# Expert activations: three 192-column matmuls a chunk into one sum, in place of one of 384 and one of 192

### What does this kernel compute?

```python
def peer_ffn(h, w_pq, sub_keys_1, sub_keys_2, w_u, w_v):
    ...
    experts = e1 * PEER_KEYS + e2
    gates = jax.nn.softmax(sc, axis=-1).astype(h.dtype)
    ...
    def expert_block(args):
        hb, ib, gb = args
        u = jnp.take(w_u, ib, axis=0)
        a = jnp.einsum('td,tkd->tk', hb, u)
        c = gb * jax.nn.gelu(a)
        vv = jnp.take(w_v, ib, axis=0)
        return jnp.einsum('tk,tkd->td', c, vv)
```

### Which lines change?

The long matmul is cut in two, so that all three products of a chunk add into the same 192 columns of the bank, and no halves are left to add. The gelu reads the bank itself and writes `CTS`; TensorE waits for the gelu of the item two before. For the last two items of the first quarter VectorE copies the sums out (`take_sums`) and the gelu works on the copy. `ps` is PSUM, `QTR` is 32, `SD` 192, `KC` 16, `P` 128, `RAW` 4.

```diff
 # TensorE, activations(i, s, q)
             pe.wait_ge(lo_done, 4 * i + (u_first[q] + s + 1))
-            pe.wait_ge(sums_done, 4 * i + (q * QTR + s + 1))
-            both_parts = ps[:, s % 2, 0:2 * SD].rearrange("p (n t) -> p n t", n=2)
-            for k0 in range(0, KC, 2):
-                for k in (k0, k0 + 1):
-                    pe.matmul(both_parts, hi_e[:, e % 3, k * P:(k + 1) * P], hT[:, k, :, 0:SD], start=(k == 0),
-                              stop=False, skip_group_check=True)
-                for k in (k0, k0 + 1):
-                    mm = pe.matmul(ps[:, s % 2, 0:SD], lo_e[:, e % 5, k * P:(k + 1) * P], hT_hi[:, k, 0:SD],
-                                   start=False, stop=(k == KC - 1), skip_group_check=True)
+            n = q * QTR + 4 * i + s
+            if QTR <= n < QTR + 2:
+                pe.wait_ge(sums_done, n - QTR + 1)
+            else:
+                pe.wait_ge(gelu_done, n + 1)
+            o = ps[:, s % 2, 0:SD]
+            for k in range(KC):
+                wh, wl = hi_e[:, e % 3, k * P:(k + 1) * P], lo_e[:, e % 5, k * P:(k + 1) * P]
+                pe.matmul(o, wh, hT_hi[:, k, 0:SD], start=(k == 0), stop=False)
+                pe.matmul(o, wh, hT_lo[:, k, 0:SD], start=False, stop=False)
+                mm = pe.matmul(o, wl, hT_hi[:, k, 0:SD], start=False, stop=(k == KC - 1))
             mm.then_inc(item_used, 1)
 # TensorE, outputs(...), before the first output of a quarter
-                    pe.wait_ge(sums_done, 2 + QTR * (q + 2))
+                    pe.wait_ge(gelu_done, 2 + QTR * (q + 2))
 # ScalarE, activate(i, s, q)
-            c = CTS[q % 2][:, bass.ds(4 * i + s, 1)].rearrange("p a t -> p (a t)")
-            act.wait_ge(sums_done, 4 * i + (q * QTR + s + 3))
-            act.activation(c, c, ACT.Gelu_apprx_tanh).then_inc(gelu_done, 1)
+            c, a = CTS[q % 2][:, 4 * i + s], ps[:, s % 2, 0:SD]
+            if q == 0 and 4 * i + s >= QTR - 2:
+                act.wait_ge(sums_done, s - 1)
+                a = c
+            else:
+                act.wait_ge(item_used, u_first[q] + 4 * i + s + 1)
+            act.activation(c, a, ACT.Gelu_apprx_tanh).then_inc(gelu_done, 1)
 # VectorE
-        def add_halves(i, s, q):
-
-            dve.wait_ge(item_used, 4 * i + (u_first[q] + s + 1))
-            dve.tensor_reduce(CTS[q % 2][:, bass.ds(4 * i + s, 1)].rearrange("p a t -> p (a t)"),
-                              ps[:, s % 2, 0:2 * SD].rearrange("p (n t) -> p t n", n=2), AX, ALU.add
-                              ).then_inc(sums_done, 1)
+        def take_sums(s):
+
+            dve.wait_ge(item_used, u_first[0] + QTR - RAW + s + 1)
+            dve.tensor_copy(CTS[0][:, QTR - RAW + s], ps[:, s % 2, 0:SD]).then_inc(sums_done, 1)
...
-        add_halves(LOOPS - 1, 2, 0)
-        add_halves(LOOPS - 1, 3, 0)
+        take_sums(RAW - 2)
+        take_sums(RAW - 1)
```

More of the change, by code:

```diff
@@ L2969, in _ @@
         take_scores(3)
-        dve.drain().then_inc(sums_done, 2)
         st.meet()
@@ L2989, in _ @@
                 spent += next(choosing, SPARE)
-            add_halves(n // 4, n % 4, 0)
             u_split(n // 4, n % 4, 0)
@@ L3090, in weave @@
                     low_c(0, 1, 0)
-                add_halves(i, s, 1)
                 u_split(i, s, 1)
@@ L3103, in u_part @@
                     low_c(0, 1, q - 1)
-                add_halves(i, s, q)
                 u_split(i, s, q)
```

### Where does the old version spend its time?

The page is one execution under the profiler, slowest core; times in us unless marked ns, Lnnn a source line. Parts: engine busy times, 40 slices in busy tenths (PEclk is TensorE's granted clock), DMA queues, the critical chain, the costliest instruction groups (busy, mean ns, idle before and its releaser), DMA issues.

```text
span 2844.0 us, 36698 instructions
## 1 busy us (share of the span) xinstructions
PE 2735.5 (96%) x15058; PEld 2399.4 (84%) x15058; DVE 2115.7 (74%) x2731; ACT 1321.1 (46%) x1494; POOL 230.8 (8%) x141
## 2 busy tenths in 40 slices
PE   7999978999999899999989999999999999999998
PEld 6888868778888788887879999998789978998886
DVE  4655767565668655456546899987989998999898
ACT  4544454445443444334554344554444444454444
POOL 0000000000000000000000000000211111123352
PEclk9999999899999999999999999999999999999999
DMA  6555544235545345544544566768999999999997
GB/s 245 179 209 175 185 158 164 95 135 170 183 152 192 109 173 180 185 166 148 180 156 158 206 213 226 243 240 347 401 391 382 378 424 376 380 362 397 398 403 283
DMA packets 113110, 693.09 MB, mean 244 GB/s; under 512 B 12904, under 2 KB 25952, under 8 KB 34416
## 3 DMA queue, kind: packets, MB, share of 16 engines
q1 hardware_dynamic: 73152, 522.03, 50.0%
q0 software_dynamic: 18832, 136.88, 12.0%
q10 hardware_dynamic: 20960, 31.84, 3.1%
HBM read 676.45 MB, written 13.63 MB: 243 GB/s over the span
## 4 chain that ended last, share of the span: by engine, by line
PE 76%; DVE 13%; ACT 5%; DMA 2%; ACTq 2%; issue 1%; DVEq 0%
PE ps L809 10%; PE ps L811 10%; PE ps L810 10%; PE ps L1270 7%; DVE lo_e L2173 5%; PE ps L1273 4%; PE ps L1310 4%; PE ps L1311 3%; PE ps L1312 3%; PE ps L1316 3%; PE ps L1315 3%; PE ps L867 3%; PE ps L869 3%; PE ps L868 3%; ACT hi_e L1409 2%; DMA raw_e<-in_w_v 2%
## 5 line engine op out<-in xcount | busy, mean ns | idle before, releaser
L2176 DVE TENSOR_TENSOR w_lo<-raw,w_hi 128x2048 fp32r<-128x2048 f32 (+3 forms) x244 | 541.3, 2228 | 308.9 <-ACT w_hi L1412 304.0
L1409 ACT ACTIVATE hi_e<-raw_e 128x2048 fp32r<-128x2048 f32 x256 | 489.4, 1913 | 320.9 <-DMA raw_e<-in_w_v 170.0
L2173 DVE TENSOR_TENSOR lo_e<-raw_e,hi_e 128x2048 fp32r<-128x2048 f32 x256 | 586.1, 2289 | 60.1 <-ACT hi_e L1409 57.5
L1412 ACT ACTIVATE w_hi<-raw 128x2048 fp32r<-128x2048 f32 (+3 forms) x244 | 452.6, 1869 | 329.8 <-DMA raw<-in_w_in_2.0 93.5
L1270 PE MATMUL ps<-hT,hi_e 128*128 128x384 f32 x2048 | 552.8, 351 | 9.1 <-DVE lo_e L2173 6.4
L809 PE MATMUL ps<-w_hi,hT 128*128 128x512 f32 (+3 forms) x1344 | 519.4, 386 | 12.1 <-DVE w_lo L2176 11.6
L811 PE MATMUL ps<-w_hi,hT 128*128 128x512 f32 (+3 forms) x1344 | 512.6, 381 | 0.0
L810 PE MATMUL ps<-w_lo,hT 128*128 128x512 f32 (+3 forms) x1344 | 512.1, 381 | 0.0
L1273 PEld LDWEIGHTS ps<-hT,lo_e 128*128 128x128 f32 x2048 | 370.5, 188 | 0.0
L1273 PE MATMUL ps<-hT,lo_e 128*128 128x192 f32 x2048 | 370.2, 262 | 0.0
L1270 PEld LDWEIGHTS ps<-hT,hi_e 128*128 128x128 f32 x2048 | 310.1, 191 | 13.2 <-DVE lo_e L2173 9.3
(11 more groups left out here) (339 smaller groups left out, 4195.6 us busy)
## 6 DMA issues: line engine op xcount, KB each, us to landing
raw_e<-in_w_u_t SPq DMA_DIRECT2D x128, 1024.0 KB, 6.3
raw_e<-in_w_v SPq DMA_DIRECT2D x128, 1024.0 KB, 9.2
raw<-in_w_in_2.0 SPq DMA_DIRECT2D x32, 1024.0 KB, 4.7
raw<-in_odd_w.0 SPq DMA_DIRECT2D x20, 1024.0 KB, 4.7
raw<-in_even_w.3608 SPq DMA_DIRECT2D x16, 1024.0 KB, 4.8
raw<-in_w_out.0 SPq DMA_DIRECT2D x16, 1024.0 KB, 4.9
raw<-in_w_out.1 SPq DMA_DIRECT2D x16, 1024.0 KB, 4.8
raw<-in_w_out_2.0 SPq DMA_DIRECT2D x16, 1024.0 KB, 4.7
```

Source lines behind the costliest of these rows:

```text
L1409: act.activation(hi_e[:, e % 3], raw_e[:, e % 5], ACT.Copy).then_inc(hi_done, 1)
L1412: act.activation(w_hi[:, s, 0:size], raw[:, s, 0:size], ACT.Copy).then_inc(hi_done, 1)
L2173: dve.tensor_tensor(lo_e[:, e % 5], raw_e[:, e % 5], hi_e[:, e % 3].bitcast(F32), ALU.subtract).then_inc(lo_done, 1)
L2176: dve.tensor_tensor(w_lo[:, s, 0:size], raw[:, s, 0:size], w_hi[:, s, 0:size].bitcast(F32), ALU.subtract).then_inc(lo_done, 1)
```

### How long did it take before?

| | before |
|---|---|
| time, median of 3 runs | 2848.08 us |
| profiled execution: its span | 2844.0 us |
| TensorE busy | 2735.5 us (96%) |
| VectorE busy | 2115.7 us (74%) |
| ScalarE busy | 1321.1 us (46%) |
| DMA | 693.09 MB, mean 244 GB/s |
| granted TensorE clock in the stages from 1550 to 2750 us | 1.00 |
| adding the halves, VectorE | 128 x 0.551 us (median) |
| gelu, ScalarE | 128 x 0.364 us |

### What did the forecast say?

The prediction took TensorE's time for a chunk of weights as the bound in the four U stages. It summed 2848 + 16 (three matmuls a chunk) - 5 (fewer waits) = 2859 us, with a range of 2838 to 2874 us.

### Did it help?

New time over old: 1.0297, so slower.

| | before | after |
|---|---|---|
| time, median | 2848.12 us (4 runs) | 2933.32 us (4 runs, 2932.59 to 2935.03) |
| ratio | | 1.0297, 95% interval 1.0284 to 1.0309 |
| span of the profiled execution | 2844.0 us | 2930.8 us |
| matmuls in the U stages | 4096 | 6144 |
| VectorE busy | 2115.7 us | 2063.2 us |

What follows compares the result with a forecast made beforehand.

Steps and rivals of the forecast that it cites:

- the likelier side: Whole kernel: chances were slower by over 0.2% 0.60, within 0.2% 0.20, faster by over 0.2% 0.20.
- the forecast growth of 0.008 us a chunk: TensorE, U stages: a chunk goes from 0.286 to 0.294 us, 16 us more over 2048 chunks, about as uncertain as itself.
- The credit for taking the add from VectorE: U stages: VectorE saves 70 us of reduces, but only 5 us of TensorE's 9.1 us of waits are credited.
- The gelu on the bank: U stages: the gelu reads the bank for about its former time; two banks still give it a whole item of time.
- a matmul of 192 columns takes 0.098 us: TensorE, U stages: the price of each short matmul, three a chunk after the change, making 0.294 us.
- the third weight load: TensorE, U stages: three matmuls and three weight loads a chunk instead of two, taken at 0.098 us each.
- the split: TensorE's 0.57 us per pair of chunks, read as 0.188 us for 384 columns and 0.098 us for 192.
- The way to a faster kernel: TensorE, U stages: 192 columns need only some 0.093 us, a chunk 0.280 us, saving 13 us: 2830 us; chance of faster 0.20.
- U stages as one: All four U stages: TensorE sets the pace and hardly waits for VectorE, with 9.1 us of idle before the long matmuls.

### Why was the prediction wrong?

**The main cause.** The change adds a third load of f32 weights to each chunk, and behind a matmul of 192 columns a load of 128 weight columns does not fit: matmuls start every 0.111 us, where the 192 columns themselves are 0.080 us (0.42 ns each, from the 0.227 us of 512 columns and the 0.120 us of 256). With 128 moving columns the changed kernel still takes 2932.1 us and with 224 it takes 2932.5 us; with half the weight columns loaded it takes 2810.3 us, and with bf16 operands, whose loads are shorter, 2798.6 us. The changed kernel's own operands are float32r, which the profile prints as f32. A chunk went from 0.287 to 0.333 us, an item in U2 and U3 from 4.59 to 5.36 us, the kernel from 2848.1 to 2933.3 us.

**What held.** Slower was the likelier side as forecast, for the reason given: TensorE sets the pace in U2 and U3, and three matmuls cost more than two over the same columns. But the forecast growth of 0.008 us a chunk was, by the prediction's own words, no larger than its error, so the side was right with some luck. The credit for taking the add from VectorE was forecast at 5 us, and with the old matmuls, the halves not added and the rest of the change kept the kernel takes 2840.9 us, 8 us less than the kernel before. The gelu on the bank costs nothing: 330 ns in place of 364 ns.

**The step that failed.** The prediction said that a matmul of 192 columns takes 0.098 us, so that a chunk grows by 0.008 us and the kernel by 16 us. It counted the third weight load, but gave it no price beyond that. Measured, the short matmul takes 0.111 us, and a chunk grows by 0.046 us: 2048 chunks make 94 us of that, less what the waits and the stages with another bound gave back. The 0.098 us was about half of 0.20 us, the time from the first of two short matmuls to the next long one. But the two steps in it are 0.088 and 0.111 us, and they are not alike, because a record behind a long matmul starts late by about 0.024 us and the lateness is taken back in the step after the first short one (why the records have it so stays open). So the split gave the long matmul 0.014 us too much (0.188 us, where sixteen long ones in a row start every 0.173 us) and the short one 0.013 us too little. For a chunk of one each the two errors cancel, which is why nothing looked wrong; for a chunk of three short ones they add up.

**What was in the trace.** The trace before holds no float32r matmuls of under 256 columns in a row, from which the price could be read. The row that looks like one, f32 matmuls of 128 columns that start every 0.112 us just ahead of the U stages, has operands of plain f32. In plain f32, 128 columns start every 0.110 us with only 15 weight columns too, and 256 columns every 0.219 us (0.120 us in float32r), so its 0.112 us is no sign of the load. As a price it would have given 0.336 us a chunk and about 100 us more, close to what was measured, but not for a reason that these rows show. The prediction took the price of the short matmul from a mixture of long and short ones instead.

**The way to a faster kernel** that it named, a short matmul of 0.093 us, is what the columns alone would cost with the 0.014 us on top that f32 matmuls of 256 and 512 columns show. It is not wrong about the columns: with bf16 operands the same 192 columns start every 0.085 us. It left the load out.

**U stages as one.** The prediction took TensorE as the bound in all four. In U0 VectorE held items back by 0.2 us (4.79 us, against 4.60 us with the add gone), and in the gated part of U1 an item takes about 6.06 us with the old matmuls, with the cross products grouped in bf16 and with everything in bf16. From first start to last end these two stages grew by 18.7 us each, the other two by 24.8 us each, so these shares moved the sum by some 12 us, not by 85.

**A version that beats both.** With high by high in f32, then both cross products in bf16, the sum in one bank and the gelu reading it, the kernel takes 2838.3 us, a ratio of 0.9957 (0.9943 to 0.9972) to the kernel before. The cross products then carry the upper 16 bits of their operands alone. The kernel before, with only the product of its low weights in bf16 and sixteen matmuls of each kind in a row, comes to the same (2837.9 us, 0.9960).

### What carries over to other kernels?

Count weight loads before columns: cutting a long float32r matmul in two adds a load, and with 128 weight columns, behind a matmul whose columns take less than 0.11 us, the load is what you pay. Take the price of a matmul from a run of its own kind in the trace, or a whole round, never from the steps inside a mixture of lengths. Its own kind includes the type of its operands, which the program tells where the profile prints f32 for two types. Where a wait or an add is taken off an engine beside the path, its worth is what the path waited for it (8 us here), not its busy time (70 us).

### What was not expected of the hardware?

- A load of 128 float32r weight columns sets a floor of 0.111 us between matmuls: 128, 192 and 224 moving columns all start every 0.111 to 0.112 us, 256 every 0.120 us. With 64 weight columns it is 0.089 us, with bf16 0.085 us at 192 columns and 0.057 us at 128.
- Matmuls of plain f32 and of float32r print alike as f32, but 256 columns start every 0.219 us in the one and every 0.120 us in the other.
- Changing between float32r and bf16 matmuls twice a chunk cost 0.018 us a chunk (0.302 us in turn, 0.284 us grouped); over 2048 chunks that is 37 us, and the two runs differ by 28 us.
- Records of matmuls start up to 0.024 us late behind a longer matmul: 0.198 and 0.088 us in turn for 384 and 192 columns, where matmuls of 384 columns in a row start every 0.173 us and of 192 every 0.111 us.
